# A streaming encoder layer on 8 cores: transposing transfers from unit 8 on, one cache and one state transfer, other stage views, sample units reordered, last block by halves

### What does this kernel compute?

```python
def layer(h, p, conv_hist, pool_hist, pos, g_mix, w_in, conv_w, conv_b, pool_w, pool_scale,
          w_out, g_ple, w_ple_gate, w_ple):
    hn = rmsnorm(h, g_mix)
    proj = hn @ w_in                                   # 1024 x 3072
    hA, bA, cA, zA, vB, zB = jnp.split(proj, [...], axis=-1)
    yA, new_conv = short_conv_mixer(hA, bA, cA, zA, conv_hist, conv_w, conv_b)
    yB, new_pool = pooling_mixer(vB, zB, pool_hist, pos, pool_w, pool_scale)
    h = h + jnp.concatenate([yA, yB], axis=-1) @ w_out # 1024 x 1024
    gate = jax.nn.sigmoid(rmsnorm(h, g_ple) @ w_ple_gate)
    h = h + (p @ w_ple) * gate
    return h, new_conv, new_pool
# short_conv_mixer: u = cA*hA; b * conv3(u) * silu(z); state: the last 2 rows of u
# pooling_mixer: windows 2/4/8/16; (window mean - v) @ pool_w * scale * silu(z); state: last 15 rows of v
# a final rmsnorm closes it
```

### What does the change do?

Which blocks are transposed by a transfer: input blocks from unit 8 on (before: 10), output blocks from the first on (before: the third). Caches and states are each one array, loaded and stored through the tile `cch` by one transfer, with copies by GpSimd between it and US/VS/UP/VP. US and VS move out of the gate weights into the space of the embedding weights and of `pT[1]`. Gate and embedding weights use eight views. In units 4 to 7 the transposes, the pooling matmul and the gate conversions stand elsewhere in the programs. Unit NALL-1, the last block, goes by halves.

```diff
-        SUV = wgb[:, 5:8, :].bitcast(F32).rearrange("p k n -> p (k n)")
-        US = [SUV[:, c * 136:(c + 1) * 136]... for c in range(4)]
+        SUV = wpb[:, :, :].bitcast(F32).rearrange("p k n -> p (k n)")
+        SU3 = pT[1][:, :, :].bitcast(F32).rearrange("p k n -> p (k n)")
+        US = [SU3[:, c * 136:(c + 1) * 136]... for c in range(3)]
+        cch = sb("cch", [128, 272], F32)
...
-        rest_views = [V_XO + 1, V_XO + 2, V_XO + 3, V_GFIN]
+        rest_views = [V_XO + 1, V_XO + 2, V_XO + 3, V_YT[0], V_YT[1], V_TH, V_GFIN, V_PIN, V_XO + 1, V_XO + 2]
...
         def n_by_dma(q):
-            return tr_unit.get(q, 0) >= 10
+            return tr_unit.get(q, 0) >= 8
         def o_by_dma(r):
-            return 2 <= r < o0[NPS - 1] - 1
+            return r < o0[NPS - 1] - 1
... tensor_program
-                if n in tr_at and not n_by_dma(tr_at[n]):
+                if n in tr_at and not n_by_dma(tr_at[n]) and not 4 <= n < 8:
                         n_transposes(tr_at[n])
-                if n in g_at:
+                if n == NALL - 1:
+                    e.wait_ge(v_oT, o_on_pe(RL + 1))
+                    for hf in range(2):
+                        gate_half(RL, hf)
+                        ple_half(RL, hf)
+                elif n in g_at:
                     gate(g_at[n])
+                    if n > NU:
+                        o_transposes(w_at[n])
                     ple(g_at[n])
-                if 1 <= n < 8:
+                if 1 <= n < 4:
                     pool_mm(n - 1)
+                    if 4 <= n < 8:
+                        n_transposes(tr_at[n])
                     proj(take("B", n, 0), winB, c, 0, src, T, pe_b)
                     proj(take("B", n, 1), winB, c, 1, src, T, pe_b)
+                if 4 <= n < 8:
+                    pool_mm(n - 1)
... scalar_program
-                if n == 7:
-                    convert(("gate", 1), ...)
-                if n == 8:
-                    convert(("gate", 3), ...)
-                if n == 8:
-                    e.wait_ge(v_c2, NS_DONE)
-                    e.wait_ge(v_pl, NS_DONE)
-                    e.wait_ge(d_states, 16 * 8)
-                    for k in (5, 7):
-                        convert(("gate", k), ...)
+            for n in range(4, NS_DONE):
+                u_copy(n)
+                square1(norm_at[n])
+                conv0(n)
+                silu_a(n)
+                v_copy(n)
+                scale1(norm_at[n])
+                if n >= 5:
+                    convert_gate(2 * (n - 5) + 1)
+                silu_b(n)
... vector_program
+            for n in range(4, NS_DONE):
+                u_mul(n)
+                stat1(norm_at[n])
+                taps(n)
+                b_mul(n)
+                copy_hnT(tr_at[n])
+                pooled(n - 1)
+                if n >= 5:
+                    convert_gate(2 * (n - 5))
+                if gof(n) < 2:
+                    window_sum(n)
+                mix_b(n - 1)
... gpsimd_program
+            e.wait_ge(d_cch, 16)
+            for c in range(4):
+                e.tensor_copy(out=US[c][:, :, 0:2], in_=cu[:, c, :, :]).then_inc(g_cch, 1)
+                e.tensor_copy(out=VS[c][:, :, 1:16], in_=cv[:, c, :, :]).then_inc(g_cch, 1)
... sync_program
-            for c in range(4):
-                e.dma_start(out=US[c][:, :, 0:2], in_=cconvT[:, c, :, :]).then_inc(d_cache, 16)
-                e.dma_start(out=VS[c][:, :, 1:16], in_=cpoolT[:, c, :, :]).then_inc(d_cache, 16)
+            e.dma_start(out=cch[:], in_=caches).then_inc(d_cch, 16)
...
-            load_stage(("gate", 0))
-            load_xo(0)
-            for k in range(1, 4):
+            for k in range(4):
                 load_stage(("gate", k))
             load_xn(9)
-            load_p(0)
-            load_stage(("gate", 4))
-            load_stage(("gate", 5))
+            load_xo(0)
+            for k in range(4, 7):
+                load_stage(("gate", k))
             load_xn(10)
-            for n in range(4 * SPOS, NS_DONE):
-                states(n)
-            load_stage(("gate", 6))
             load_stage(("gate", 7))
             load_stage(("ple", 0))
             load_stage(("ple", 1))
-            load_xo(1)
+            load_p(0)
             e.wait_ge(s_stg[V_GFIN], STG_USES[V_GFIN])
             e.dma_start(out=gfin[:], in_=gfin_in).then_inc(d_gfin, 16)
+            e.wait_ge(g_st, 8)
+            e.dma_start(out=state_s, in_=cch[:, :]).then_inc(d_states, 16)
+            load_xo(1)
```

More of the change, by code:

```diff
@@ L337, in build @@
                     use_bank(("G", r, hf), (a_th, 2 * r + hf + 1))
+                if n > NU:
+                    use_tr(("O", w_at[n]), (v_oT, o_on_pe(w_at[n] + 1)))
                 for hf in range(2):
                     use_bank(("P", r, hf), (v_gp, 2 * r + hf + 1))
-            if n >= 8 and n <= NU:
+            if 8 <= n <= NU:
                 use_bank(("M", n - 1), (v_m, n))
@@ L468, in wout, with gate_half, ple_half @@
                     mm.then_inc(pe_w, 1)
+            def gate_half(q, hf):
+                b = take("G", q, hf)
+                for k in range(8):
+                    mm = e.matmul(b[:, :], lhsT=hbT[:, k, :], rhs=wgb[:, k, hf * 512:(hf + 1) * 512],
+                                  start=(k == 0), stop=(k == 7))
+                mm.then_inc(pe_g, 1)
+            def ple_half(q, hf):
+                m, i, j = oblock[q]
+                b = take("P", q, hf)
+                for k in range(2):
+                    mm = e.matmul(b[:, :], lhsT=pT[m % 2][:, k, j * 128:(j + 1) * 128],
+                                  rhs=wpb[:, k, hf * 512:(hf + 1) * 512], start=(k == 0), stop=(k == 1))
+                mm.then_inc(pe_p, 1)
             def gate(q):
@@ L478, in gate @@
                 for hf in range(2):
[L479 to L483, removed]
+                    gate_half(q, hf)
             def ple(q):
-                m, i, j = oblock[q]
-                e.wait_ge(g_pT, m + 1)
+                e.wait_ge(g_pT, oblock[q][0] + 1)
                 if q == 0:
@@ L491, in ple @@
                 for hf in range(2):
[L492 to L496, removed]
+                    ple_half(q, hf)
             e.wait_ge(d_idb, 16)
@@ L620, in square3, with square3_half, tanh_half @@
                              accum_out=st3[:, q:q + 1]).then_inc(a_sq3, 1)
+            def square3_half(hf):
+                x = xo[:, RL % NXO, hf * 512:(hf + 1) * 512]
+                e.wait_ge(v_addl, hf + 1)
+                e.activation(out=hn[RL % 2][:, hf * 512:(hf + 1) * 512], in_=x, func=AF.Square,
+                             accum_out=st3[:, RL + hf:RL + hf + 1]).then_inc(a_sq3, 1)
+            def tanh_half(q, hf):
+                e.wait_ge(pe_g, 2 * q + hf + 1)
+                e.activation(out=th[:, hf * 512:(hf + 1) * 512], in_=bank("G", q, hf)[:, :], func=AF.Tanh,
+                             scale=st2[:, q:q + 1]).then_inc(a_th, 1)
             def u_copy(n):
@@ L690, in scalar_program, with convert_gate @@
             convert_in(("in", 0, 5))
-            for n in range(NU):
-                i, c = n // 4, n % 4
+            def convert_gate(k):
+                convert(("gate", k), wgb[:, k, :], scale=prm[:, 8 + k:9 + k])
+            for n in range(4):
                 u_copy(n)
[L694 to L699, removed]
+                if n >= 1:
+                    e.wait_ge(v_hu, n)
+                e.wait_ge(pe_hA, 2 * n + 1)
+                e.activation(out=t16h[:, 0:HALO], in_=bank("hA", n, 0)[:, 0:HALO], func=AF.Copy).then_inc(a_hh, 1)
+                conv0(n)
+                if n in norm_at:
+                    square1(norm_at[n])
+                silu_a(n)
+                if n < 3:
+                    convert_in(("in", n + 1, 2))
+                    convert_in(("in", n + 1, 3))
+                if n in norm_at:
+                    scale1(norm_at[n])
+                e.wait_ge(pe_hB, n + 1)
+                e.activation(out=VP[gof(n)][:, 0, 0:16], in_=bank("hB", n)[:, 0:HALO], func=AF.Copy).then_inc(a_hv, 1)
+                v_copy(n)
+                silu_b(n)
+                if n < 3:
+                    convert_in(("in", n + 1, 5))
+            for k in (6, 7):
+                convert(("out", k), woutb[:, k, :])
+            for n in range(4, NS_DONE):
+                u_copy(n)
+                square1(norm_at[n])
+                conv0(n)
+                silu_a(n)
+                v_copy(n)
+                scale1(norm_at[n])
+                if n >= 5:
+                    convert_gate(2 * (n - 5) + 1)
+                silu_b(n)
+            for n in range(NS_DONE, NU):
+                u_copy(n)
                 conv0(n)
@@ L709, in scalar_program @@
                     scale1(norm_at[n])
[L710 to L716 removed]
+                if n == NS_DONE:
+                    convert_gate(7)
                 if n in g_at:
                     square3(g_at[n])
[L719 to L726, removed]
+                cast_h(w_at[n])
```

(137 more changed lines are left out.)

115 lines of the change are left out of this document (50 added, 65 removed).

### What did one profiled run look like?

The page is one execution under the profiler, slowest core; times in us unless marked ns, Lnnn a source line. Parts: engine busy times, 40 slices in busy tenths (PEclk is TensorE's granted clock), DMA queues, the critical chain, the costliest instruction groups (busy, mean ns, idle before and its releaser), DMA issues.

```text
span 705.8 us, 11092 instructions; the slowest of 8 cores (696.6 to 705.8 us)
## 1 busy us (share of the span) xinstructions
PE 635.1 (90%) x3208; PEld 296.3 (42%) x3208; DVE 336.9 (48%) x586; ACT 351.7 (50%) x588; POOL 266.0 (38%) x307
## 2 busy tenths in 40 slices
PE   1878767369999999999999999999999999999992
PEld 1334553124444444444444444444444444444441
DVE  3355652144544454545554455445454554454553
ACT  4356442325555555555555555555555444444452
POOL 2042420315336533453335432643254325423443
PEclk9999998689999999999999999999999999999997
DMA  8899556986433643454434344534453322231122
GB/s 251 204 337 317 176 177 48 61 190 253 122 114 76 164 101 110 119 150 111 108 108 141 119 119 120 150 121 120 119 120 90 90 75 84 75 105 61 61 94 86
DMA packets 82155, 92.55 MB, mean 131 GB/s; under 512 B 62112, under 2 KB 62880, under 8 KB 82096
## 3 DMA queue, kind: packets, MB, share of 16 engines
q1 hardware_dynamic: 32464, 79.51, 37.8%
q10 hardware_dynamic: 49632, 12.33, 10.4%
HBM read 62.02 MB, written 17.48 MB: 113 GB/s over the span
## 4 chain that ended last, share of the span: by engine, by line
PE 78%; DMA 11%; SPq 4%; issue 2%; DVE 2%; ACT 1%; POOL 1%; POOLq 0%; ACTq 0%; DVEq 0%
PE PB L410 42%; PE PB L481 16%; PE PB L466 15%; DMA xn<-xp 5%; PE PB L494 4%; DMA yT<-w_in 3%; DMA xo<-w_ple 2%; SPq L1141 1%; SPq L1174 1%; PE PB L454 1%; POOL xo L1048 1%; ACT winA L671 1%; SPq L1173 0%; PE TR L429 0%; POOL st L997 0%
## 5 line engine op out<-in xcount | busy, mean ns | idle before, releaser
L410 PE MATMUL PB<-hnT,winA 128*128 128x512 bf16 x992 | 230.8, 387 | 7.8 <-ACT winA L671 7.8
L997 POOL TENSOR_TENSOR st<-st,nh 128x1 f32<-128x1 f32 x99 | 57.2, 577 | 281.4 <-DVE st L752 147.8
L410 PEld LDWEIGHTS PB<-hnT,winA 128*128 128x128 bf16 x992 | 98.2, 99 | 128.8 <-issue 17.5
L481 PE MATMUL PB<-wgb,hbT 128*128 128x512 bf16 x528 | 121.3, 383 | 1.8 <-DVE hbT L777 1.4
L466 PE MATMUL PB<-woutb,yT 128*128 128x512 bf16 x512 | 115.7, 379 | 1.2 <-DVE yT L873 1.2
L410 PE MATMUL PB<-hnT,winB 128*128 128x512 bf16 x512 | 115.7, 379 | 0.0
L1048 POOL TENSOR_TENSOR xo<-xo,th 128x1024 f32<-128x1024 f32 x33 | 77.7, 2353 | 31.7 <-DVE th L791 31.7
L481 PEld LDWEIGHTS PB<-wgb,hbT 128*128 128x128 bf16 x528 | 51.9, 99 | 65.6 <-issue 4.9
L784 DVE TENSOR_TENSOR xo<-PB,xo 128x512 f32<-128x512 f32 x66 | 45.5, 691 | 63.7 <-PE PB L466 63.7
L466 PEld LDWEIGHTS PB<-woutb,yT 128*128 128x128 bf16 x512 | 49.9, 98 | 60.8 <-issue 1.4
L410 PEld LDWEIGHTS PB<-hnT,winB 128*128 128x128 bf16 x512 | 49.9, 98 | 59.4
(11 more groups left out here) (108 smaller groups left out, 587.4 us busy)
## 6 DMA issues: line engine op xcount, KB each, us to landing
xn<-xp SPq DMA_DIRECT2D x32, 512.0 KB, 6.0
xo<-xp SPq DMA_DIRECT2D x32, 512.0 KB, 3.5
yp<-xo SPq DMA_DIRECT2D x32, 512.0 KB, 2.9
xo<-w_in SPq DMA_DIRECT2D x9, 512.0 KB, 13.6
pin<-ppT SPq DMA_DIRECT2D x8, 512.0 KB, 5.9
yT<-w_in SPq DMA_DIRECT2D x6, 512.0 KB, 10.9
xo<-w_gate SPq DMA_DIRECT2D x6, 512.0 KB, 11.4
th<-w_in SPq DMA_DIRECT2D x3, 512.0 KB, 11.8
```

Of the source, the lines that this page charges most:

```text
L410: mm = e.matmul(dst[:, 0:n], lhsT=wts[:, c, k, r * 128:(r + 1) * 128], rhs=src[:, k, 0:n], start=(k == 0), stop=(k == 7))
L481: mm = e.matmul(b[:, :], lhsT=hbT[:, k, :], rhs=wgb[:, k, hf * 512:(hf + 1) * 512], start=(k == 0), stop=(k == 7))
L997: e.tensor_tensor(out=col, in0=col, in1=nh[:, :], op=ALU.pow).then_inc(done, 1)
```

### How long did it take before?

| what | value |
|---|---|
| median of 3 runs | 707.24 us |
| the profiled execution's own time | 707.29 us |
| its span, slowest core (2) | 705.8 us |
| spans of the eight cores | 696.6 to 705.8 us |
| TensorE busy | 635.1 us, 90% |
| VectorE, ScalarE, GpSimd busy | 336.9, 351.7, 266.0 us |
| moved by DMA | 92.55 MB, 82155 packets, 62112 of them under 512 B |

### What was predicted before the run?

The prediction took TensorE to bound the kernel almost everywhere, with the recoverable loss in the start. Its terms, 22 - 3 + 5 + 5 + 3 + 2 = 34 us, rounded up to 37, gave 670 us, 80% between 661 and 683 us.

### Faster or slower?

Change in run time: -4.5%.

The kernel after takes 0.9548 of the time before, 95% interval 0.9464 to 0.9632, which is about 676 us against 707.66 us (the plain median of four executions, 685.25 us, holds two in which some cores of one die ran at a lower clock, which the ratio leaves out, so that it rests on the other two, 678.62 and 673.85 us). It lies within the predicted 661 to 683 us.

A forecast was written before the change was run, and what follows sets the result against it.

The forecast's parts named there:

- The stretch from 100 to 160 us, 22 us: Start, units 8 and 9 and the samples' state stores: untying late loads, small stores and shared memory returns 22 us.
- the knot: From 100 to 160 us: small state stores on the input blocks' queue, and three gate weight slices waiting for memory they share.
- No transpose on TensorE behind a late block: Units 8 and 9: with no TensorE transpose there, a late block cannot block one; part of the 22 us.
- Ten views instead of four: Loads of the last weights, at the start: ten views in place of four, part of the 22 us.
- New waits, 3 us: At the start: transfers that the faster start pulls together cost 3 us of new waits, taken off the 22 us.
- Sample units, 5 us: Between 80 and 100 us: of 9 us of idle TensorE the new order returns about 5, a third at risk.
- Cache loads, 5 us: Early in the queue: one load for eight small cache loads gives the weights about 6 us, of which 5 count.
- The end, 3 us: Last block: the 2.35 us GpSimd addition and what follows by halves on faster engines, a transposition hidden behind matmuls: 3 us.
- Steady units, 2 us: Steady part, 200 to 690 us: nothing to gain except by the transposes the change moves, counted as 2 us.
- The clock, 3 us by rounding: Whole sum: 34 us rounded up to 37 because an idle TensorE also lost clock.

### Why was the prediction right?

The forecast was 670 us, 661 to 683, and the kernel takes about 676 us. The main cause is measured: the small packets of the samples' state stores. With caches and states made compact and nothing else changed, the time falls by 2.4% (ratio 0.9756, 17 us); with the small transfers put back into the changed kernel its whole gain is lost (ratio 1.001). All other parts together bring the slowest core nothing while these transfers stand. It is the stores more than the cache loads: of the 19.8 us that the compact arrays alone gain at the second gate block, 1.5 us are there when the sample units start. The stores write 4096 rows of 8 and 60 bytes, 136 KB in all; before, from 113 to 140 us the DMA engines move mostly under 100 GB/s, though busy for more than half of almost every slice, and an input block of 512 KB takes 20.1 us to land. As one array of 1088 bytes per partition the same bytes land in 4.7 us.

The small stores cost time in two ways. Loads issued beside them land late: an input block after 20.07 us and the last weights after 14.45 us, against 7.08 and 7.16 us with compact arrays alone. And they hold the memory that the samples share with weights until they have landed, where GpSimd's copies into one array free it at once. The traces tell which way counted where; no run separates the copies from the one transfer.

The Trainium skill, page "DMA: Bandwidth & Descriptors", section "Specifications", gives 512 B as the smallest transfer for line rate, with a read-modify-write below it. The trace agrees in the outcome (4280 of 4784 packets under 512 B, at a mean of 63 GB/s); a read-modify-write no run here shows.

Point by point:

- **The stretch from 100 to 160 us, 22 us.** The prediction took the knot for three things at once: slow stores in the same queue, gate slices that share memory with the samples, and late input blocks. The size holds: from the last A matmul of the samples to the second gate block the slowest core needs 69.1 us before and 48.1 us after, 21 us less. Compaction alone gives 17 us, and with it the earlier issue of two input blocks 4 to 9 us more (ratio 0.9623). The shared memory was not the last wait in the kernel before: it was free at 146 us, while the last gate slice landed at 149.1 us. It counts where loads are not late: in the changed kernel the samples share memory with the embedding weights, and with the small stores put back these waited 21.0 us for it. What frees it in time is GpSimd's copy (by 98.84 us), which the prediction does not name.
- **No transpose on TensorE behind a late block.** This step failed. The transposing transfers alone make the kernel 0.6% slower (ratio 1.0056), and the changed kernel without them is as fast (0.9567 against 0.9548). TensorE's wait moved from the transpose to the gate, 20.5 us in one piece: what is late for a transpose is late for the matmul behind it, and the transposing transfer itself took 18.6 us among the small stores.
- **Ten views instead of four.** It is ten slices that go through eight views (a view is a buffer not yet in use that holds fp32 weights until they are converted); with four views the changed kernel takes 675.35 us in the one execution that can be compared, the same. What helped was the order of the loads: input blocks no longer stand long behind a load whose view is not free. Before, SyncE issued nothing from 72 to 94 us, while it waited for the first residual block's view, and the DMA engines were idle from 81 us on.
- **New waits, 3 us.** There was one, 5.1 us, and on one core of eight: on core 5, the slowest of this execution, the transposing transfer of an output block, issued at 131.56 us, took 9.79 us to land, and the 16 gate matmuls after the wait took 5.30 us in place of 3.62 us. On the other cores TensorE waited at most 0.4 us there. The direction was foreseen; here it makes this core the slowest, with a span of 677.1 us against 668.2 to 672.2 us for the other seven.
- **Sample units, 5 us.** The term was too large: from the first to the last of their 128 matmuls with the A weights 23.5 us before, 21.9 us after, so 1.6 us, and the median of the eight cores gains less still (23.6 and 22.9 us). Their chain through VectorE and GpSimd stayed, as the prediction feared.
- **Cache loads, 5 us.** The load is worth this only together with something that the prediction did not have. With compact arrays alone unit 1 of the first tile starts 3.7 us earlier (35.26 against 38.96 us), but unit 2 then waits 4.36 us for ScalarE to convert its weights and runs its first 16 matmuls in 6.38 us behind that wait, and the sample units start only 1.5 us earlier. The changed kernel converts these weights before it scales the sample block; there unit 2 waits 1.37 us and its matmuls take 3.61 us, and the sample units start 7.6 us earlier. With the small transfers put back into the changed kernel they start 3.4 us earlier than before, so that 4.2 of the 7.6 us are the one load's and the rest the new order's.
- **The end, 3 us.** Too large: from VectorE's copy of the last transposed block to the end it is 16.7 us before and 15.1 us after, 1.6 us. The halves save the 2.35 us addition on GpSimd, but the last block's tanh now starts at 665.93 us behind the square of the block before it, and the last norm's statistic waits behind that block's scaling on VectorE.
- **Steady units, 2 us.** Nothing: no transpose moved there, and both kernels are busy over 99% of it at full clock.
- **The clock, 3 us by rounding.** About right: before, three groups of 16 matmuls between 110 and 160 us run at a lowered clock (granted 0.60, 0.70 and 0.63 while they run), each behind a wait of TensorE, in 5.83, 4.84 and 5.58 us in place of 3.62 us, 5.4 us in all; after it is one group of 5.30 us (0.68), 1.7 us.

That the total came so near owes something to luck. Three terms were too large (samples, end, steady units: 10 us predicted, 3.2 measured), and one step, the transposes, brought nothing; the start before the samples gave 7.6 us where 5 were counted, by a reordering that the prediction did not name. In the two traces that is 30.2 us up to the second gate block; behind it core 5 loses 3.1 us again, 1.7 of them to the lowered clock, and the end returns 1.6 us.

### What carries over to other kernels?

Count packets, not bytes: beside 136 KB in rows of 8 and 60 bytes an input block took 20 us to land and not 7, and when the DMA share is high and the GB/s are low, look at what is small. Copy such rows into one array on an engine that has time, and transfer that; the copy also frees their memory before the transfer has begun. Then read the issuing engine's own timeline for stretches in which it issues nothing: every load that waits for a buffer holds up all loads behind it, so the ones whose buffers are free go first. When one wait is shortened, look for the next on another engine: the quicker cache load paid in full only with a new order of ScalarE's work. Moving an operation to another engine because TensorE waits in it gains nothing while what it waits for comes as late as before.

### What did the runs show of the hardware?

- A store of a sample state's 60 byte rows, 30 KB, takes 15.8 us from issue to landing (median of four, with 18.1 us for the 4 KB ones beside them), the compact one of 136 KB 4.7 us. The matching loads of the same shapes have medians of 3.8 and 4.3 us, though the first pair took over 10 us. That writing small rows out costs more than reading them in is suggested and not shown, since they ran beside other traffic.
- A transposing transfer of an output block issued among the small stores took 18.3 us, against a median of 3.1 us in the kernel before, where none overlapped them: it is not apart from the plain queue's traffic. The one of 9.79 us in the changed kernel was issued at 131.56 us, while the input block's transposing transfer ahead of it, issued at 119.2 us, was still under way (19.0 us); on the other cores that one took 12.7 to 14.9 us and the output block's 3.2 to 5.0 us.
- SyncE itself is held by small transfers: single issues took 5.76 and 7.32 us on this core, where that of a 512 KB load takes about 0.4 us:

```profile
114.70 5.76 SPq L1158 DMA_DIRECT2D sconv_s<-wgb  x1
120.56 2.62 SPq L1160 DMA_DIRECT2D spool_s<-wgb  x1
123.26 7.32 SPq L1158 DMA_DIRECT2D sconv_s<-wgb  x1
```

These are lines of SyncE's timeline in the kernel before.
